# Two of nine final norms moved from VectorE to GpSimd, in two steps each

## What was changed

For token tiles 1 and 3 VectorE stops behind the reciprocal. GpSimd multiplies the tile by the reciprocal into the staging buffer (one step), waits for that, and multiplies the buffer by the gain in place (second step). It signals `y_pool`, for which SyncE waits ahead of these two stores; `y_ready` counts the other seven. GpSimd waits for the store of tile 1 ahead of tile 3, as VectorE did.

```diff
--- before.py
+++ after.py
@@ -1832,6 +1832,8 @@
                 gsig_done, silu_done, g_done, g_hi_done, g_lo_done = (sem("gsig_done"), sem("silu_done"), sem("g_done"),
                                                                      sem("g_hi_done"), sem("g_lo_done"))
                 dn_ready, dn_ev, main5 = sem("dn_ready"), sem("dn_ev"), sem("main5")
+                POOL_TILES = (1, 3)
+                y_scaled, y_pool = sem("y_scaled"), sem("y_pool")
                 y_ready, y_out, fgain_in = sem("y_ready"), [sem("y_out0"), sem("y_out1")], sem("fgain_in")
                 ft_ready, ft_done, ft_out = sem("ft_ready"), sem("ft_done"), sem("ft_out")
                 fss_done, fsd_done, frs_done = sem("fss_done"), sem("fsd_done"), sem("frs_done")
@@ -1873,7 +1875,10 @@
                         round_(i, PREP5)
                     round_(NF - 1, LAST5)
                     for t in range(NT):
-                        sp.wait_ge(y_ready, t + 1)
+                        if t in POOL_TILES:
+                            sp.wait_ge(y_pool, POOL_TILES.index(t) + 1)
+                        else:
+                            sp.wait_ge(y_ready, t + 1 - sum(n < t for n in POOL_TILES))
                         if t < NT - 1:
                             sp.dma_start(o["y_prompt"][0, P * t:P * t + P, :], yst[:, t % 2, :]).then_inc(y_out[t % 2], 16)
                         else:
@@ -1891,6 +1896,17 @@
                 @block.gpsimd
                 def _(pool):
                     pool.memset(up[:, :, 0:2], 0.0).then_inc(up_init, 1)
+                    pool.wait_ge(cv_done, 12 * NF)
+                    pool.wait_ge(up_tail, 8 * NF)
+                    pool.wait_ge(fgain_in, 16)
+                    for t in POOL_TILES:
+                        pool.wait_ge(frs_done, t + 1)
+                        if t >= 2:
+                            pool.wait_ge(y_out[t % 2], 16 * (t // 2))
+                        pool.tensor_scalar(yst[:, t % 2, :], x1[:, t, :], rs5[:, NT + t:NT + t + 1], None,
+                                           ALU.mult).then_inc(y_scaled, 1)
+                        pool.wait_ge(y_scaled, POOL_TILES.index(t) + 1)
+                        pool.tensor_tensor(yst[:, t % 2, :], yst[:, t % 2, :], gain[:, :], ALU.mult).then_inc(y_pool, 1)
 
                 @block.scalar
                 def _(act):
@@ -2079,6 +2095,8 @@
                         dve.wait_ge(fsd_done, t + 1)
                         r, at = slice(0, DEC if t == NT - 1 else P), slice(NT + t, NT + t + 1)
                         dve.reciprocal(rs5[r, at], sd5[r, at]).then_inc(frs_done, 1)
+                        if t in POOL_TILES:
+                            return
                         dve.wait_ge(frs_done, t + 1)
                         dve.wait_ge(dn_ev, 18 * (NF - 1) + 2 * t + 2)
                         if t >= 2:
```

## The computation

```python
def rmsnorm(x, g):
    xf = x.astype(jnp.float32)
    y = xf * lax.rsqrt(jnp.mean(xf * xf, axis=-1, keepdims=True) + EPS)
    return (y * g.astype(jnp.float32)).astype(x.dtype)
...
    x = x + (jax.nn.silu(gate) * val) @ w_down
...
    y_prompt = rmsnorm(xp, final_g)
    y_sample = rmsnorm(xs, final_g)
```

## Where the time went without the edit

| | |
|---|---|
| time, median of 3 runs | 1689.78 us (1686.48 to 1690.25) |
| profiled execution, its own time | 1687.1 us |
| profiled execution, span | 1685.3 us |
| TensorE busy | 1629.6 us, 97% |
| VectorE busy | 1151.5 us, 68% |
| ScalarE busy | 609.3 us, 36% |
| GpSimd busy | 104.2 us, 6% |
| mean granted TensorE clock | 0.995 |
| eight stores of 512 KB to `y_prompt`, median from issue to landing | 2.6 us |
| store of 256 KB to `y_sample`, from issue to landing | 2.9 us |

### Its profile

How to read it: one execution, slowest core, us unless ns; L and a number is a source line. 1 busy time by engine, 2 the same in 40 slices (tenths; PEclk the granted TensorE clock), 3 DMA queues, 4 the chain that set the end, 5 groups by cost and what they waited for, 6 DMA issues and landing times. The chain is left out here.

```text
span 1685.3 us, 26563 instructions
## 1 busy us (share of the span) xinstructions
PE 1629.6 (97%) x9718; PEld 1506.8 (89%) x9718; DVE 1151.5 (68%) x1660; ACT 609.3 (36%) x1541; POOL 104.2 (6%) x80
## 2 busy tenths in 40 slices
PE   7999998998999999999999999999999999999997
PEld 6987887887987999999979999999999999999996
DVE  5579899799796243455577675676766667676677
ACT  5546546446454234211154231322313122131224
POOL 0000000000000124332320000000000000000000
PEclk9999999999999999999999999999999999999999
DMA  6320320401323422633312110211102012020102
GB/s 190 87 76 20 95 58 20 128 26 49 94 78 106 162 93 79 231 97 103 100 42 76 38 56 20 62 37 50 50 25 62 29 46 62 25 62 21 54 13 109
DMA packets 145799, 119.16 MB, mean 71 GB/s; under 512 B 6747, under 2 KB 130111, under 8 KB 145720
## 3 DMA queue, kind: packets, MB, share of 16 engines
q1 hardware_dynamic: 145720, 118.09, 22.7%
HBM read 95.57 MB, written 22.50 MB: 70 GB/s over the span
## 5 line engine op out<-in xcount | busy, mean ns | idle before, releaser
L1696 PE MATMUL bank<-h2hi,whi 128*128 128x364 f32 (+1 forms) x1056 | 347.7, 329 | 2.3 <-PEq L1702 2.3
L1696 PE MATMUL bank<-h2lo,whi 128*128 128x364 f32 (+1 forms) x1056 | 347.6, 329 | 0.0
L1696 PE MATMUL bank<-h2hi,wlo 128*128 128x364 f32 (+1 forms) x1056 | 347.5, 329 | 0.0
L1473 DVE TENSOR_TENSOR x<-bank,x 128x512 f32<-128x512 f32 x240 | 160.5, 688 | 150.4 <-PE bank L1463 145.3
L1463 PE MATMUL bank<-whi,mlh 128*128 128x512 f32 x608 | 218.2, 390 | 2.6 <-DVE x L1473 1.4
L1696 PEld LDWEIGHTS bank<-h2hi,whi 128*128 128x128 f32 x1056 | 199.0, 188 | 2.8 <-issue 2.4
L1696 PEld LDWEIGHTS bank<-h2lo,whi 128*128 128x128 f32 x1056 | 199.0, 188 | 0.4
L1696 PEld LDWEIGHTS bank<-h2hi,wlo 128*128 128x128 f32 x1056 | 199.0, 188 | 0.0
L837 DVE SCALAR_TENSOR_TENSOR c_sb<-u,dww,c_sb 128x1118 f32<-128x1118 f32 x120 | 165.8, 1382 | 2.6
L1463 PEld LDWEIGHTS bank<-whi,mlh 128*128 128x128 f32 x608 | 114.1, 188 | 26.4 <-issue 3.4
L1463 PE MATMUL bank<-w5hi,mlh 128*128 128x512 f32 x352 | 137.0, 389 | 0.0
(11 more groups left out here) (223 smaller groups left out, 3249.5 us busy)
## 6 DMA issues: line engine op xcount, KB each, us to landing
wraw<-in_w_up SPq DMA_DIRECT2D x88, 256.0 KB, 3.2
wraw<-in_w_in SPq DMA_DIRECT2D x30, 512.0 KB, 4.9
wraw<-in_w_down SPq DMA_DIRECT2D x44, 256.0 KB, 2.7
scr_gate<-gst SPq DMA_DIRECT2D x11, 544.0 KB, 4.3
gch<-scr_gate SPq DMA_DIRECT2D x16, 364.0 KB, 3.8
xt<-in_x_prompt SPq DMA_DIRECT2D x8, 512.0 KB, 5.2
kpast<-in_cache_sb_k SPq DMA_DIRECT2D x16, 256.0 KB, 5.4
wraw<-in_w_out SPq DMA_DIRECT2D x16, 256.0 KB, 2.8
```

Of the source, the lines that this page charges most:

```text
L1473: dve.tensor_tensor(y, bank[banks[d % len(banks)]][:, :], y, ALU.add).then_inc(down_ev, 1)
L1696: mm = pe.matmul(bank[(3 * tau + c) % 4][:, 0:c1_ - c0], w[:, ws], x[:, k, c0:c1_], start=(k == 0 and n == 0), stop=(k == KT - 1 and n == 2))
```

## Forecast, written ahead of the run

TensorE bounds the kernel until 1657 us, then waits for staging buffers and ordered stores set the end. GpSimd's slower tiles move the last norm from 1680.65 to about 1683.6, plus 3 us: 1692.8 us, range 1688.8 to 1696.3.

## On the chip

The edit hardly moved the run time (+0.37%).

The changed kernel took 1694.29 us in the median of ten runs (1691.74 to 1700.47), beside 1689.49 us for the kernel before in the same comparison. The ratio is 1.0037, with a 95% interval of 1.0028 to 1.0046: slower by 0.37%, or 6.2 us (4.7 to 7.8). The two medians by themselves lie 4.8 us apart, at the lower end of that interval.

What follows compares the result with a forecast made beforehand.

Steps and rivals of the forecast that it cites:

- VectorE is freed of two norms: VectorE, last 25 us: loses two norms, about 2.4 us with spacing; alone brings the last norm forward by perhaps 1.5 us.
- Tile 3 starts only when tile 1's store has landed: Shared staging buffer: tile 1 stored by 1669.6, tile 3 starts only then, ready near 1673.5 against 1669.4 before.
- the norm of tile 5 waits for the store of tile 3: VectorE: norm of tile 5 waits for store 3 (1676.2), moving tile 7's adds from 1674.57 to near 1677.5.
- the four pieces in series: From tile 1's reciprocal (1663.0): GpSimd tile 1, its store, GpSimd tile 3, its store, until store 3 at 1676.2.
- The small stores and the store of tile 4 move back: Stores in tile order: four small ones behind tile 3 and tile 4's move to 1673.8 to 1676, landing near 1678.7.
- the norm of tile 6 waits for that store and the last norm for another: VectorE: tile 6's norm waits for store 4, ends near 1680.2; its store lands near 1683, then the last norm runs.
- GpSimd's one-input step takes 1.1 to 1.6 us: GpSimd: estimated from the 128x128 select at 295 ns; with 2.49 us for the two-input step, about 3.9 us per tile.
- the 3 us of the forecast: End of the kernel: the last norm at about 1683.6 instead of 1680.65, so plus 3 us.
- within 0.2%: Whole kernel: time stays within 0.2% of the kernel before, chance 0.50.
- slower by more: Whole kernel: slower by over 0.2%, chance 0.46.
- The way to the other side: Fast one-input step, transfers landing in 2.6 us or less, VectorE's freed time counting: ends 1.5 us earlier, at 1688.3.

## Looking back

### Why the prediction was right in kind and too small in size

The main cause: GpSimd needs 5.3 us for a final norm that VectorE does in 1.28, and that duration reaches VectorE through the odd staging buffer, which tiles 1, 3, 5 and 7 share, and through the stores that are issued in tile order. In the changed kernel VectorE stood 3.45 us ahead of the norm of tile 4 and 4.44 us ahead of that of tile 5, both for stores. The stretch from the last slice's first add to the last norm grew from 25.88 to 31.61 us. With staging buffers of their own for GpSimd's tiles and the stores of VectorE's tiles sent ahead, it was 25.82 us again and the kernel took 1691.08 us; with GpSimd's first step left out, so that its tiles lack the factor, 26.20 us and 1691.09. The changed kernel took 1694.29 us and was slower by 0.37% (0.28 to 0.46).

- *VectorE is freed of two norms, but that is worth 1.5 us at most, since the last norm waits for a store.* No run shows this gain by itself. With both waits gone the stretch was only 0.06 us shorter than before: GpSimd's second tile, its store, the four small stores of the convolution's state and the next store of the odd buffer were on the chain to the end. The prediction also let TensorE bound the kernel only until 1657 us. In the chain of waits of the kernel before it stands until 1675.15 (`1657.43 16.35 PE bank L1463 x72`, then `1673.78 1.37 PE bank L1431 x6`). Its last product ended 20.45 us behind the first add in the kernel before and again with both waits gone, which limits how far VectorE's last adds can move forward.
- *Tile 3 starts only when tile 1's store has landed, and the norm of tile 5 waits for the store of tile 3.* Right. The chain shows the four pieces in series, 16.6 us from the reciprocal of tile 1 to the norm of tile 5, where the prediction counted 13.2. With own buffers alone the kernel took 1692.64 us, and 2.4 of the 5.7 us came back.
- *The small stores and the store of tile 4 move back, the norm of tile 6 waits for that store and the last norm for another.* In the changed kernel these stores moved back, but neither norm waited for one (the last norm began 0.19 us after its reciprocal began): the chain through the odd buffer alone set the end. The wait for the store of tile 4 appears once that chain is cut: with own buffers it held the norm of tile 6 for 0.97 us. A wait that the prediction does not have came earlier: the store of tile 2 stood behind that of GpSimd's tile 1, and the norm of tile 4 waited 3.45 us for it. It was hidden behind the chain: sending the stores of tiles 2 and 4 first, with the buffers shared, only made the wait of tile 5 7.66 us long, and gave 0.07 us.
- *GpSimd's one-input step takes 1.1 to 1.6 us, estimated from its 128x128 select of 295 ns, so one tile takes about 3.9 us.* This is the term that was mis-sized: the step took 2.85 us, one tile 5.3. Scaled by its eightfold size alone the select would have given 2.4 us; the middle of the estimate takes about half of the 295 ns for a fixed part, for which no row was given. The step stands twice in series, so the excess over the middle is 2 x (2.85 - 1.35) = 3.0 us. Added to the 3 us of the forecast it gives 6.0, and the stretch grew by 5.73. That the rest fits so well is in part luck: the series of four pieces was 3.4 us longer than counted, some 0.4 us more than these two steps explain, and behind it, where the two waits did not come, the way to the last norm was some 0.6 us shorter than counted.
- *1692.8 us, within 1688.8 to 1696.3; within 0.2% held likeliest with 0.50, slower by more with 0.46.* The time lies in the range, which was wide enough for a gain of 1 us and a loss of 6.5. The outcome was the second likeliest: with the step at its measured size, slower would have been the forecast. The way to the other side, a fast one-input step, falls with the 2.85 us.

The Trainium skill, page "GPSIMD Engine Reference", section "Engine selection", says that GpSimd does one-input elementwise work at roughly line rate and two-input work about two times slower than VectorE. The trace agrees on the second half only: 2.41 us, against 1.22 us for VectorE's two-input subtraction of the same size. GpSimd's one-input multiplication was slower still, 2.85 us. VectorE's one-input step on 128x364 values took 0.47 us, which scaled by size is about 1.3 us for this tile, an estimate. Here the measurement decides.

### What to carry to other kernels

An engine with time to spare is no free place for work whose result returns through shared, ordered resources. Before moving it, write down who next needs the buffer and what stands behind it in the store queue, and count the slow engine's duration once for every time that it stands in that series. Two such waits can cover for each other, so that taking one away shows little: here the store order was worth 0.07 us with the shared buffer and 3.37 us without it. And price an operation on an engine from a row of the same operation and size; where there is none, let the range cover the nearest row scaled by size.

### What the runs showed of the hardware that I had not expected

GpSimd's multiplication of a 128x1024 tile by one scalar per partition took longer (2.85 us) than its multiplication by a second tile (2.41 us). VectorE is not the reason: with only the store order changed it stood idle for the last 2.36 us of one such step and the whole of the two-input step behind it (1675.66 to 1680.50), and they took 2.85 and 2.39 us.

VectorE's norm, whose two large inputs lie in SBUF, was drawn out when it fell into GpSimd's two-input step: 2.31 us with own buffers, 2.92 with own buffers and the other order, 1.99 and 2.28 with one step, instead of 1.28. In the 2.92 us case the norm began at 1675.82 and GpSimd's step ended at 1677.66; the end of the norm, 1678.74, is 1.08 us behind that, a little less than one norm of 1.28, as if it had stood until GpSimd was nearly done. In the other three cases it is 1.07 to 1.09 us. VectorE's adds, with one input in PSUM, kept 0.67 to 0.69 us beside the same step. Beside the one-input step five norms in four kernels kept 1.28 to 1.29 us (in the changed kernel the one at 1665.75, inside 1664.28 to 1667.13); a sixth took 1.55 us (own buffers and the other order), and a pair of adds into which such a step began took 1.41 instead of 1.28 (the other order alone). In the changed kernel itself no norm met a two-input step, so this is no part of its loss.

The Trainium skill, page "SBUF — State Buffer", section "Who interferes with whom", says that a VectorE instruction with two SBUF inputs contends with a GpSimd instruction that reads SBUF, and that one with at most one SBUF input, outside VectorE's modes that use two ports, does not. The traces agree for the two-input step and the adds beside it. For the one-input step, which reads SBUF too, they do not: five of six norms ran unchanged, and the 1.55 us of the sixth and the 1.41 us of the adds stay unexplained.
